# Down steps of a two-level product: the order of GpSimd's weight sums, VectorE's differences of squared quarters and ScalarE's copies

## The diff under test

Five places change, all in phase G, and in every block:

1. ScalarE makes the left copy of the third step before the right one (`HIGH_ORDER` follows).
2. GpSimd makes the second step's low part right behind the first step's, ahead of the wait for the sample product and of the sum of line 2912.
3. GpSimd's wait for S2, which stood before its sum q11 + s2, stands before the sum of line 2912.
4. VectorE makes the second step's left low part behind the early square of u12 (it stood before the sums of that half), and adds the sample product between S3 and S2 (it stood before S3).
5. VectorE makes the third step's left low part before the second step's first addition (it stood behind it).

No instruction is added or removed but for the wait that moves.

```diff
--- before.py
+++ after.py
@@ -2541,7 +2541,8 @@
         ND, NU = 1 + 7 * 4, 7 * 4
         W_S3, W_S2, W_S4, W_S1, W_T1, W_T2, W_T3, W_T4, H_S1, H_S4 = range(10)
         HIGH_ORDER = [("up", P1), ("up", P2), ("up", P6), ("up", P7), ("up", P4), ("up", P5), ("left", P1), ("up", P3), ("right", P1),
-                      ("left", P2), ("right", P2)] + [(side, k) for k in (P6, P7, P4, P5, P3) for side in ("right", "left")]
+                      ("left", P2), ("right", P2), ("left", P6), ("right", P6)] + [
+                          (side, k) for k in (P7, P4, P5, P3) for side in ("right", "left")]
         KEPT, KEPT_AS = (P1, P6, P7), {P1: u11, P6: u12, P7: u22}
         SUMMED, SUMMED_AS = (P2, P4, P5, P3), {P2: (u11, u11), P4: (u21, u22), P5: (u22, u22), P3: (u12, u12)}
         SQUARED = ("u11", "u21", "u22", "u12 early", "u12 late")
@@ -2846,7 +2847,9 @@
                 right_high_part(b, P2)
                 if last:
                     tile_squares(NCH)
-                for k in (P6, P7, P4, P5, P3):
+                left_high_part(b, P6)
+                right_high_part(b, P6)
+                for k in (P7, P4, P5, P3):
                     right_high_part(b, k)
                     left_high_part(b, k)
                     if last and k == P5:
@@ -2905,12 +2908,13 @@
                 quarter_in(pool, b, "w12")
                 pool.tensor_tensor(ta, w12, w11, ALU.subtract).then_inc(pool_sums, 1)
                 right_low_part(b, P1)
+                right_low_part(b, P2)
                 pool.wait_ge(d_psum, ND * b + 1)
                 quarter_in(pool, b, "w22")
                 pool.wait_ge(pool_sums, sums_count(b, W_T1))
                 pool.wait_ge(right_split, 7 * b + P1 + 1)
+                pool.wait_ge(u_added, difference_count(b, "S2"))
                 pool.tensor_tensor(w11, w22, ta, ALU.subtract).then_inc(pool_sums, 1)
-                right_low_part(b, P2)
                 right_low_part(b, P6)
                 pool.tensor_tensor(w12, w22, w12, ALU.subtract).then_inc(pool_sums, 1)
                 right_low_part(b, P7)
@@ -2918,7 +2922,6 @@
                 pool.wait_ge(right_split, 7 * b + P2 + 1)
                 pool.tensor_tensor(w21, w21, w11, ALU.subtract).then_inc(pool_sums, 1)
                 right_low_part(b, P4)
-                pool.wait_ge(u_added, difference_count(b, "S2"))
                 pool.wait_ge(left_split, 7 * b + P2 + 1)
                 pool.tensor_tensor(q11, q11, s2, ALU.add).then_inc(pool_sums, 1)
                 right_low_part(b, P5)
@@ -3013,24 +3016,23 @@
                 for p in UNITS[P5]:
                     summed(b, P5, p)
                 hidden_squared(b, "u22")
-                left_low_part(b, P2)
                 summed(b, P3, 0)
                 summed(b, P3, 1)
                 hidden_squared(b, "u12 early")
+                left_low_part(b, P2)
                 summed(b, P3, 2)
                 summed(b, P3, 3)
                 hidden_squared(b, "u12 late")
+                dve.wait_ge(u_squared, squared_count(b, "u12 late"))
+                dve.tensor_tensor(q21, q11, q21, ALU.subtract).then_inc(u_added, 1)
                 dve.wait_ge(d_psum, ND * b + 1)
                 dve.tensor_tensor(x1s, x1s, PS[:, 7, 0:256], ALU.add).then_inc(d_taken, 1)
-                dve.wait_ge(u_squared, squared_count(b, "u12 late"))
-                dve.tensor_tensor(q21, q11, q21, ALU.subtract).then_inc(u_added, 1)
                 dve.wait_ge(u_added, difference_count(b, "S3"))
                 dve.tensor_tensor(s2, q22, q21, ALU.subtract).then_inc(u_added, 1)
                 for p in range(4):
                     added(b, P1, p)
-                added(b, P2, 0)
                 left_low_part(b, P6)
-                for p in range(1, 4):
+                for p in range(4):
                     added(b, P2, p)
                 added(b, P6, 0)
                 left_low_part(b, P7)
```

## The computation

```python
u = rmsnorm(x, g_ffn) @ w_up                      # (1056 tokens, 1024) @ (1024, 4096)
x = x + jnp.square(jax.nn.relu(u)) @ w_down       # (.., 4096) @ (4096, 1024)
```

## Baseline

| what | us |
|---|---|
| median of three runs | 1500.14 |
| lowest and highest | 1499.92 and 1503.34 |
| the profiled execution's own time | 1504.5 |
| its span, first to last instruction | 1502.7 |
| TensorE busy in the span | 1412.1 (94%) |
| VectorE busy | 1020.5 (68%) |
| GpSimd busy | 602.2 (40%) |
| ScalarE busy | 532.2 (35%) |
| mean granted TensorE clock | 0.986 |

### Profiler output for the unedited kernel

The page is one execution under the profiler, slowest core; times in us unless marked ns, Lnnn a source line. Parts: engine busy times, 40 slices in busy tenths (PEclk is TensorE's granted clock), DMA queues, the critical chain, the costliest instruction groups (busy, mean ns, idle before and its releaser), DMA issues.

```text
span 1502.7 us, 28686 instructions
## 1 busy us (share of the span) xinstructions
PE 1412.1 (94%) x11826; PEld 1242.5 (83%) x11826; DVE 1020.5 (68%) x1759; ACT 532.2 (35%) x917; POOL 602.2 (40%) x454
## 2 busy tenths in 40 slices
PE   6999999999999889898997999999999999999996
PEld 4989989999998566685777979797988989797984
DVE  6883655568852677664527895958687685958588
ACT  6342322322221567543313333332323333332324
POOL 2121221888710000002218572827456372827453
PEclk9999999999999999999999999999999999999998
DMA  7412103722206732297000322131303122131312
GB/s 210 169 42 61 29 15 62 111 67 75 63 8 216 278 120 71 101 384 258 29 3 29 114 67 104 56 114 41 108 23 128 43 87 84 56 115 43 114 32 116
DMA packets 109811, 144.59 MB, mean 96 GB/s; under 512 B 26738, under 2 KB 78774, under 8 KB 107762
## 3 DMA queue, kind: packets, MB, share of 16 engines
q1 hardware_dynamic: 107618, 138.04, 29.3%
q0 software_dynamic: 2064, 4.72, 0.8%
HBM read 126.31 MB, written 21.14 MB: 98 GB/s over the span
## 4 chain that ended last, share of the span: by engine, by line
PE 78%; DVE 11%; issue 6%; ACT 3%; POOL 1%; DMA 1%; SPq 0%; DVEq 0%; ACTq 0%; POOLq 0%
PE PS L343 7%; PE PS L344 7%; PE PS L345 7%; PE PS L2706 6%; PE PS L2708 6%; PE PS L2707 6%; PE PS L2745 5%; PE PS L2746 5%; PE PS L2747 5%; PE PS L1647 2%; PE PS L1668 2%; PE PS L1687 2%; PE PS L2199 2%; PE PS L2201 2%; PE PS L2200 2%
## 5 line engine op out<-in xcount | busy, mean ns | idle before, releaser
L2745 PE MATMUL PS<-R_wb,R_ua 128*128 128x512 f32 x448 | 178.0, 397 | 10.9 <-DVE R_ua L2951 8.8
L2973 DVE TENSOR_TENSOR R_x<-R_x,PS 128x512 f32<-128x512 f32 x256 | 161.5, 677 | 20.1 <-PE PS L2747 20.1
L2746 PE MATMUL PS<-R_wb,R_ua 128*128 128x512 f32 x448 | 174.7, 390 | 0.0
L2747 PE MATMUL PS<-R_wb,R_ua 128*128 128x512 f32 x448 | 174.6, 390 | 0.0
L2874 POOL TENSOR_TENSOR R_wb<-R_slot,R_wb 128x1024 fp32r<-128x1024 f32 x56 | 146.0, 2607 | 42.0 <-ACT R_wb L2782 42.0
L2623 DVE TENSOR_TENSOR R_wb<-R_slot,R_wb 128x1024 fp32r<-128x1024 f32 x56 | 83.2, 1486 | 98.0 <-ACT R_wb L2617 98.0
L604 POOL TENSOR_TENSOR R_w<-R_wstage,R_w 128x1024 fp32r<-128x1024 f32 x29 | 75.0, 2589 | 176.2 <-ACT R_w L599 176.2
L2782 ACT ACTIVATE R_wb<-R_slot 128x1024 fp32r<-128x1024 f32 x56 | 59.4, 1060 | 240.1 <-PE PS L2747 131.7
L343 PE MATMUL PS<-xn_high,R_w 128*128 128x352 f32 x384 | 125.9, 328 | 3.2 <-ACT R_hscr L733 2.0
L343 PE MATMUL PS<-R_w,xn_low 128*128 128x256 f32 x432 | 125.6, 291 | 0.0
L344 PE MATMUL PS<-xn_low,R_w 128*128 128x352 f32 x384 | 123.2, 321 | 2.2 <-issue 2.2
(11 more groups left out here) (441 smaller groups left out, 3848.3 us busy)
## 6 DMA issues: line engine op xcount, KB each, us to landing
R_slot<-in_w_up SPq DMA_DIRECT2D x32, 512.0 KB, 3.9
R_slot<-in_w_down SPq DMA_DIRECT2D x32, 512.0 KB, 3.3
R_t<-x_sums SPq DMA_DIRECT2D x7, 2112.0 KB, 7.7
R_wstage<-in_w_in SPq DMA_DIRECT2D x28, 512.0 KB, 4.2
R_cache<-in_cache_attn_v SPq DMA_DIRECT2D x56, 256.0 KB, 8.9
R_cache<-in_cache_attn_k SPq DMA_DIRECT2D x28, 256.0 KB, 5.8
R_cache<-in_cache_attn_k SPq DMA_DIRECT2D x7, 1024.0 KB, 9.7
bias_by_distance_copies<-bias_by_distance POOLq DMA_DIRECT2D x1, 4608.0 KB, 27.2
```

Of the source, the lines that this page charges most:

```text
L2745: pe.matmul(out, ul[:, f, ts], wh[:, f, :], start=(f == 0 and k in OPENS), stop=False, skip_group_check=True)
L2746: pe.matmul(out, uh[:, f, ts], wl[:, f, :], start=False, stop=False, skip_group_check=True)
L2747: mm = pe.matmul(out, uh[:, f, ts], wh[:, f, :], start=False, stop=(f == 1), skip_group_check=True)
L2973: ins = dve.tensor_tensor(part, part, PS[:, product_bank(k, p), :], ALU.add)
```

## Forecast, written ahead of the run

The prediction took GpSimd's chain from the third step's low part to end each block; starting 0.32 us later over 8 blocks adds 2.6 us to the 1500.14 us median, giving 1502.7 us, range 1499.0 to 1506.5.

## On the chip

New time over old: 1.0027, so close to no change.

Over 13 runs each, the changed kernel has a median of 1504.99 us (1503.29 to 1509.67) and the kernel before 1501.7 (1499.92 to 1505.32). The ratio is **1.0027**, 95% interval 1.0016 to 1.0038: 2.4 to 5.7 us slower. Forecast were 1502.7 against a median of 1500.14, a ratio of 1.0017.

The account below looks back on a forecast made before the run.

Parts of the forecast that it names:

- the fixed stretch: GpSimd's chain from the third step's low part to the block's end: the end is 949.43 plus 27.92 us.
- GpSimd never waits for TensorE to any effect: Claim about GpSimd's chain from the third step's low part, starting at 949.43 us, to 976.26 us.
- TensorE's lead at the third step: TensorE was to be 2.7 us ahead at the third step, and to have lost that lead later in the block.
- the two new waits: TensorE was to wait 1.2 us before the fourth step and 1.4 us before the fifth.
- The early square: VectorE's square, held by GpSimd, was to end at 938.67 us, letting TensorE's sample product start 0.93 us earlier.
- The first rival: VectorE's first difference gets the port before GpSimd's second-step low part: 0.08 us later a block, 1500.8 us; chance 0.20.
- the third, the late square held by GpSimd: GpSimd's second-step low part comes ahead of VectorE's late square: 8 us later than before, 1508.5 us; chance 0.14.
- The second, the lead kept: TensorE keeps 0.93 + 0.43 + 1.23 us a block, 20.7 us in all, giving 1479.4 us; chance 0.08.
- Second difference: VectorE's line 3028 was to run 944.82 to 946.04 us, near 1.22 instead of 3.29, with GpSimd made to wait.
- Third step's low part: GpSimd's low part of the third step was to start at 949.75 instead of 949.43 us, 0.32 later.
- The sum: Over the eight blocks, 8 x 0.32 = +2.6 us, moving the median from 1500.14 to 1502.7 us.
- The lower bound: ScalarE's left copy before the right one keeps GpSimd's third-step low part from starting before 949.49 us: +0.07 a block, +0.6 us.

Follow-up runs that it names:

- e3: The kernel before with one edit, VectorE's left low part of the second step behind the early square; 0.9947 of before, period 83.33 us.
- e1: The changed kernel with GpSimd's wait for S2 back before q11 + s2, so the third step's sum is not held; 1.0074 of the kernel before.
- e2: The changed kernel with ScalarE's right copy of the third step before its left one again; 1.0078 of the kernel before.
- e6: e3 with VectorE making S3 before it adds the sample product; 1.0013 of the kernel before, period 84.26 us.
- e7: e6 with VectorE's left low part of the third step one addition later; 0.9967 of the kernel before, period 83.72 us.
- e8: e3 with GpSimd's wait for S2 ahead of the third step's sum, second step's low part still behind it; 1.0071 of the kernel before.
- e4: The changed kernel with GpSimd's sums for the fourth and fifth step each one place earlier; 0.9935 of the kernel before, period 83.16 us.

## Afterwards

### Why the prediction was right

- **What bounds the kernel.** The forecast said that the end of a block hangs on GpSimd's chain and not on TensorE's waits. The table and the rows of the copy show it, with one correction. The forecast let the fixed stretch begin at GpSimd's low part of the third step. From there it is 74.2 to 74.3 before, in the change and in e3, but 75.2 in e1, e2 and e6, where the fourth step's sum is held; it is fixed only from the copy on. And "GpSimd never waits for TensorE to any effect" was a tie before and is false in e7 and e8. Neither touches the sum of the forecast, since the fourth step's sum takes 2.4 both before and after. That TensorE's lead at the third step would be waited for again is seen in the two new waits: 1.2 and 1.4 were forecast before the fourth and fifth step; the profile's idle times are 1.04 and 1.24, the distances of the starts 1.42 and 1.63, less 0.23 each 1.2 and 1.4.
- **The early square.** 0.93 earlier, worked out with the square held by GpSimd: it took 1.18 and ended 0.94 before the last up matmul, as 938.67 said. The sample product starts 0.84 earlier (0.21 behind the last up matmul, not 0.12). By the rule of the Trainium skill's page "SBUF — State Buffer", section "SBUF: two separate sides", the square had to be held, and the trace of the changed kernel agrees.
- **Who gets the port first.** GpSimd, by 0.2, as forecast (1.45 against 1.65). The first rival is out. So is the third, the late square held by GpSimd: it took 0.71. (Its time was a little off: 8 us on 1500.14 are 1508.1, not 1508.5.) The second, the lead kept, is out by the two new waits and by the time.
- **Second difference.** Ends 6.41 after the last up matmul, forecast 6.43; 1.21 long, forecast 1.22.
- **Third step's low part.** 10.24, forecast 10.14; before, 9.82. The tenth is in the hand-over from VectorE's difference to GpSimd's held sum, 0.17 where I took 0.08.
- **The sum.** 0.32 a block was forecast, 0.36 measured. Eight times that is 2.9 us; the interval of the runs, 2.4 to 5.7, contains it. The centre of the interval lies above it (4.1), and no row of the blocks explains the difference.
- **The lower bound.** That even the lower bound leaves "no gain" was right for this arrangement, but for the reason of ScalarE's order only. What the forecast didn't see is that one of the change's parts, the left low part of the second step behind the early square, is a gain of 0.77 a block by itself, and that the rest takes 1.13 away. It treated the early square as worth nothing since its lead is waited for later, "unless the chain starts earlier too". With the square's edit alone the chain does start earlier: the earlier sample product lets GpSimd's third-step sum start at 2.25 instead of 3.09, ScalarE's copy follows TensorE's first step, and the third step's low part starts at 9.02 instead of 9.82. In the changed kernel the hold makes that sum wait for VectorE until 6.58, the low part starts at 10.24, and the chain loses this start. e3 shows the gain and the table the loss. Which of the added parts takes how much of the 1.13 isn't a sum of single prices: the hold is worth +1.26 in one order and costs 0.75 or 1.84 in others.

### What to carry to other kernels

A wait in front of the busiest engine is worth its length only if the next engine's chain moves with it: find the last instruction from which the rest of the period has a fixed length, and count every edit by what it does to that. Where two engines share a port, an operation's place is judged by what stands on either side of it on the other engine: asking 0.55 us before the other engine's sum (e6) instead of 0.60 after it (e3) cost 0.93 a block here; asking 0.83 after it (e7) freed the sum again and brought 0.54 of them back. So try the parts of a bundle one by one, since one may carry a gain that the others undo.

### What the runs showed of the hardware

Operations of VectorE and GpSimd that read two SBUF tensors exclude each other as whole instructions, except for the last 0.15 or so of VectorE's: a GpSimd operation of 2.40 takes 3.36 to 3.42 when it must let a whole VectorE one of 1.2 through, in every kernel here, and one that comes 0.6 after such an operation has begun takes 2.87 to 2.89 (the third step's sum in e6 and e7). When GpSimd has its next operation ready at the end of one, a VectorE operation that has been waiting goes in between; I had relied on that from the trace of before, and found it each time. What I had not expected is how fine the order is: a VectorE request that came 0.03 us after GpSimd's (e4) was held for 2.2 (3.47 instead of 1.23).
